# State-space part between the groups of the input projection, and a delta-rule recurrence in two groups of heads

## The chip, the cores and the metric

The kernel runs on one core of a Trainium2 chip. The metric is the device time of one execution in microseconds, smaller is better. The core has TensorE (matmuls, weights loaded separately), VectorE (DVE in the rows), ScalarE (ACT), GpSimd (POOL) and SyncE (SP), which here only issues DMAs. Each engine works its own queue in order; semaphores tie them together.

## The reference

Two layers over 512 rows of width 1024, all in f32. Layer 0 mixes with one input projection whose 2568 columns are u, q, k, v, gate and two logits per head. u goes through a diagonal state-space model (S5, 32 groups of 16 channels, 64 complex states), q, k, v through a short convolution and a gated delta rule with four heads in chunks of 64 rows. Both outputs go through one output projection. Then come cross-attention into 256 memory rows and a SwiGLU; layer 1 has chunked attention in the mixer's place. Cut to the mixer:

```python
proj = rms_norm(x, g) @ ab_w_in
u, q, k, v, gate, a_logit, b_logit = split(proj)
# S5
bu = einsum('bsgc,gpc->bsgp', u, b_bar)
states = scan(lambda s, b: lam_bar * s + b, bu)
y = real(einsum('bsgp,gcp->bsgc', states, c)) + d * u
h = gelu(y); a_out = h * sigmoid(h @ w_glu + b_glu)
# delta rule, per head and chunk c
q, k, v = silu(causal_conv4(q, k, v)); q, k = l2_norm(q), l2_norm(k)
w = u_new[c] - w_k[c] @ state
o = q_g[c] @ state + qk[c] @ w
state = chunk_decay[c] * state + k_tail[c].T @ w
b_out = rms_norm(o) * silu(gate)
x = x + concat(a_out, b_out) @ ab_w_out
```

## The kernel before

Large products are exact in three passes: each operand is split into a rounded high part and a low rest, and product() issues hi x hi, lo x hi and hi x lo (L325 to L327). Weights come in pieces of 1 MB into two raw slots. ScalarE writes w_hi (piece_hi, L293), VectorE w_lo (piece_lo, L297). Both are double-buffered: piece n may be written when piece n-2 has been used, which TensorE tells by panel_used. SyncE loads piece n when w_lo of piece n-2 is there.

**Projection.** 20 groups of 128 columns, each 8 x 3 matmuls of 512 rows (ab_groups_pe), two groups to a piece, ten pieces. Group n goes to PSUM bank n % 8. Groups 0 to 11 are q, k, v: VectorE makes a four-tap convolution (conv_dve, L592 and L594) and ScalarE a silu (silu_act). Groups 12 to 15 are the gate (gate_act), 16 to 19 are u (u_act). The function ab_ahead says which piece the two engines split ahead of group n: piece n // 2 + 2. VectorE also makes the table G in four parts (s5_g_dve, L766 to L768), from values that GpSimd works out (s5_params_pool).

**Between projection and recurrence.** In TensorE's order: logits_pe (L620); gdn_squares_pe (L1070, squared lengths of q and k by one-column products); s5_tables_pe (L785, turns of G into WT, and L791, the products of the padded C with G; ScalarE copies them out, L801 and L803), with logits_turn_pe inside; gates_pe (L1051, L1053, cumulated log decays); s5_states_pe (L844); s5_tm_pe (L815); s5_out_pe (L885, U2 x TM, then L892 and L896 with the carried state); s5_back_pe (L921). VectorE has logits_dve, gates_dve (with a wait for gates_act of ScalarE in the midst), s5_pad_dve (L745 to L749), gates_sums_dve, s5_v_dve (V_re, L738 to L740) beside GpSimd's V_im (L723 to L725), and s5_states_dve (L856 to L873), the scan. u is stored to DRAM and read back in another order (s5_u_sp, L828 and L833). TensorE's second half of U2 x TM waits for s5_xread, the point from which the scan reads PSUM no more.

**Recurrence.** For each of the 8 chunks (rec_pe, rec_dve, rec_act): w_k x state for four heads (L1309), q_g x state (L1314), VectorE's subtraction w (L1333), k_tail x w (L1318), four state updates (L1337), qk x w (L1321). All four heads are one group. Then the outputs are normalized, turned (L1403) and gated (L1369).

Each wait is written out by hand, so the order in the queues is the order in the code; no planner moves anything.

## Time and profile before

| | |
|---|---|
| median of 3 runs | 1783.09 us (1782.56 to 1783.38) |
| profiled execution | 1782.02 us, its span 1780.2 us |
| mean granted clock | 0.982 |
| TensorE busy | 1666.4 us, 94% of the span |
| VectorE, ScalarE, GpSimd busy | 784.6, 611.7 and 229.8 us |
| projection | 24.4 to 133.8 us |
| S5 part and gates, to the turns back | 133.8 to 220.5 us |
| delta-rule preparation and solve | 220.5 to 308.9 us |
| recurrence | 308.9 to 343 us |
| everything behind it | 343 to 1780 us |

The span is the profiled stretch; the time of an execution also holds what lies around it. A busy share says little of a stage; what ends an engine's wait there says more. Matmuls overlap, so the distance between their starts is their cost, not the duration of one.

### The profile page before, as it was taken

How to read it: one execution, taken by the hardware profiler on the slowest of the kernel's cores; microseconds unless marked ns; L12 is line 12 of the kernel's file. 1: busy time of each engine (PE TensorE's matmuls, PEld its weight loads, DVE VectorE, ACT ScalarE, POOL GpSimd, SP SyncE). 2: the span in 40 equal slices, each digit the busy share in tenths (PEclk: the TensorE clock that was granted, in tenths of full speed). 3: DMA queues.
4: the chain of work that ended last, by engine and by line, in shares of the span. 5: the costliest groups of instructions: out<-in, count | busy, mean ns of one | idle time of the engine just before them, and what ended most of it. 6: DMA issues, size and time to landing. Idle time of an engine off the chain costs nothing.

```text
span 1780.2 us, 22547 instructions
## 1 busy us (share of the span) xinstructions
PE 1666.4 (94%) x9358; PEld 1361.6 (76%) x9358; DVE 784.6 (44%) x1011; ACT 611.7 (34%) x991; POOL 229.8 (13%) x305
## 2 busy tenths in 40 slices
PE   6998589989989999999999998889998999999999
PEld 5887568877867888888888886468776878888887
DVE  5752833455452444443224445944443444444222
ACT  5224143245342422222114335634443332233110
POOL 2681223300000111111000000000000011111000
PEclk9996899999999999999999998999999999999999
DMA  6306001124201333332222231203420333333221
GB/s 205 95 24 119 1 8 61 55 95 166 95 24 48 95 95 94 94 94 94 101 97 87 96 122 44 95 24 120 144 68 24 95 88 101 95 94 94 95 95 71
DMA packets 146801, 151.85 MB, mean 85 GB/s; under 512 B 8864, under 2 KB 109344, under 8 KB 146592
## 3 DMA queue, kind: packets, MB, share of 16 engines
q1 hardware_dynamic: 146720, 150.69, 27.8%
q8 instruction: 60, 0.98, 0.2%
q14 instruction: 21, 0.17, 0.0%
HBM read 147.53 MB, written 3.15 MB: 85 GB/s over the span
## 4 chain that ended last, share of the span: by engine, by line
PE 85%; DVE 8%; ACT 3%; issue 2%; DMA 0%; SPq 0%; POOL 0%; ACTq 0%; DVEq 0%
PE ps L325 24%; PE ps L327 23%; PE ps L326 23%; PE ps L1604 2%; PE ps L1627 2%; PE ps L1961 1%; PE ps L955 1%; DVE sb L2031 1%; ACT w_hi L293 1%; PE ps L1070 1%; PE ps L1229 1%; PE ps L417 1%; ACT sb L2003 1%; PE ps L1240 1%; DVE sb L2049 1%
## 5 line engine op out<-in xcount | busy, mean ns | idle before, releaser
L325 PE MATMUL ps<-h_hi,w_hi 128*128 128x512 f32 x864 | 336.9, 390 | 4.0 <-DVE w_lo L1775 3.9
L326 PE MATMUL ps<-h_lo,w_hi 128*128 128x512 f32 x864 | 336.2, 389 | 0.0
L297 DVE TENSOR_TENSOR w_lo<-raw,w_hi 128x2048 fp32r<-128x2048 f32 x70 | 160.5, 2293 | 395.4 <-ACT w_hi L293 395.4
L293 ACT ACTIVATE w_hi<-raw 128x2048 fp32r<-128x2048 f32 x84 | 160.8, 1915 | 421.4 <-PE ps L327 420.8
L327 PE MATMUL ps<-h_hi,w_lo 128*128 128x512 f32 x704 | 273.9, 389 | 0.0
L325 PEld LDWEIGHTS ps<-h_hi,w_hi 128*128 128x128 f32 x864 | 162.2, 188 | 38.7 <-issue 4.7
L326 PEld LDWEIGHTS ps<-h_lo,w_hi 128*128 128x128 f32 x864 | 162.2, 188 | 33.6
L1775 DVE TENSOR_TENSOR w_lo<-raw,w_hi 128x2048 fp32r<-128x2048 f32 x44 | 138.1, 3138 | 53.5 <-ACT w_hi L1757 53.5
L327 PEld LDWEIGHTS ps<-h_hi,w_lo 128*128 128x128 f32 x704 | 132.1, 188 | 27.5
L1757 ACT ACTIVATE w_hi<-raw 128x2048 fp32r<-128x2048 f32 x44 | 84.3, 1916 | 160.9 <-PE ps L327 160.9
L325 PE MATMUL ps<-w_hi,a_hi 128*128 128x512 f32 x352 | 137.3, 390 | 1.7 <-DVE up L1773 1.7
L326 PE MATMUL ps<-w_lo,a_hi 128*128 128x512 f32 x352 | 137.0, 389 | 0.0
L327 PE MATMUL ps<-w_hi,a_lo 128*128 128x512 f32 x352 | 137.0, 389 | 0.0
L1785 POOL CAST a_hi<-up 128x512 f32 x44 | 27.0, 613 | 843.1 <-DVE up L1773 843.1
L325 PE MATMUL ps<-w_hi,h_hi 128*128 128x512 f32 x320 | 124.8, 390 | 2.3 <-DVE h_lo L430 2.3
L327 PE MATMUL ps<-w_hi,h_lo 128*128 128x512 f32 x320 | 124.5, 389 | 0.0
L326 PE MATMUL ps<-w_lo,h_hi 128*128 128x512 f32 x320 | 124.5, 389 | 0.0
L1773 DVE TENSOR_TENSOR up<-up,ps 128x512 f32<-128x512 f32 x44 | 30.3, 688 | 192.4 <-PE ps L327 188.7
L1753 ACT ACTIVATE up<-up 128x512 f32<-128x512 f32 x44 | 27.8, 632 | 152.0 <-DVE up L1769 152.0
L325 PEld LDWEIGHTS ps<-w_hi,a_hi 128*128 128x128 f32 x352 | 66.1, 188 | 16.1 <-DVE up L1773 2.5
L326 PEld LDWEIGHTS ps<-w_lo,a_hi 128*128 128x128 f32 x352 | 66.1, 188 | 13.7
L327 PEld LDWEIGHTS ps<-w_hi,a_lo 128*128 128x128 f32 x352 | 66.1, 188 | 13.7
(369 smaller groups left out, 2684.9 us busy)
## 6 DMA issues: line engine op xcount, KB each, us to landing
raw<-in_f_w_gate SPq DMA_DIRECT2D x44, 512.0 KB, 4.0
raw<-in_f_w_up SPq DMA_DIRECT2D x44, 512.0 KB, 5.2
raw<-in_f_w_down SPq DMA_DIRECT2D x44, 512.0 KB, 4.0
raw<-in_xa_w_kv SPq DMA_DIRECT2D x16, 1024.0 KB, 5.0
raw<-in_c_w_qkv SPq DMA_DIRECT2D x12, 1024.0 KB, 5.0
raw<-in_ab_w_in SPq DMA_DIRECT2D x10, 1024.0 KB, 5.4
raw<-in_xa_w_q SPq DMA_DIRECT2D x8, 1024.0 KB, 5.0
raw<-in_xa_w_out SPq DMA_DIRECT2D x8, 1024.0 KB, 4.9
```

The costliest lines, as they stand in the source:

```text
L293: a.activation(w_hi[:, n % 2, :], raw[n % 2], ACT.Copy).then_inc(sem("w_hi"), 1)
L297: v.tensor_tensor(w_lo(n)[:, n % 2, :], raw[n % 2], w_hi[:, n % 2, :].bitcast(F32), ALU.subtract).then_inc(sem("w_lo"), 1)
L325: pe.matmul(out, a[0], b[0], start=start, stop=False)
L326: pe.matmul(out, a[0], b[1], start=False, stop=False)
L327: return pe.matmul(out, a[1], b[0], start=False, stop=stop)
L1604: ins = pe.matmul(ps[:, 2 * (h % 2) + i // 2, (i % 2) * 256:(i % 2) * 256 + 256], qT[:, 2 * h + d, i * P:(i + 1) * P], xk_T[:, 2 * h + d, ...
L1627: ins = pe.matmul(ps[:, 6 + d, :], xv[:, s, h * XD + d * P:h * XD + (d + 1) * P], pT_x[h % 2][:, s, :], start=(s == 0), stop=(s == 1))
L1753: a.activation(gsil[:, s, :], gsil[:, s, :], ACT.Silu).then_inc(sem(f"f{l}_silu"), 1)
L1757: a.activation(w_hi[:, slot, :], raw[slot], ACT.Copy).then_inc(sem("w_hi"), 1)
L1773: v.tensor_tensor(prod[:, s, :], gsil[:, s, :], ps[:, 2 * s + 1, :], ALU.mult).then_inc(sem(f"f{l}_free"), 1)
L1775: v.tensor_tensor(w_lo(n0)[:, slot, :], raw[slot], w_hi[:, slot, :].bitcast(F32), ALU.subtract).then_inc(sem("w_lo"), 1)
L1785: g.tensor_copy(aT[0][:, at], prod[:, s, :]).then_inc(sem(f"f{l}_ahi"), 1)
```

## The change

Three things are changed.

The projection computes u first (groups 0 to 3), then q, k, v (4 to 15), then the gate (16 to 19), and uses four banks (m % 4) instead of eight. The other four serve the gates and the S5 steps, which TensorE runs between groups: logits behind 3, their turn behind 4, gates_pe behind 7, s5_tables_pe behind 11, s5_tm_pe behind 12, s5_states_pe behind 13. gdn_squares_pe and s5_out_pe stay behind the last group. The first tap of a convolution moves from VectorE to ScalarE (conv_act). VectorE and ScalarE have their S5 and gate steps between convolutions. The store and read-back of u is issued between weight pieces. V_im's second product waits for V_re. gate_act waits for s5_v, since V's scratch lies in gateT.

The scan works in place with three tiles instead of five and puts two products back into PSUM; its count of steps is the same. So the products that share its banks (gdn_squares_pe, second half of U2 x TM) wait for its end (s5_carry).

The recurrence treats heads 0 and 1 and heads 2 and 3 as two groups, with waits of their own. q_g x state goes to the other half of PSUM's rows than w_k x state and is issued between its heads. The gate products at the end (L1369) become eight of half the width, since the output's chunks are swapped in rows.

Cut to its core:

```diff
-        for i, c0 in enumerate((512, 1024, 1536, 2048, 0)):
+        for i, c0 in enumerate((0, 512, 1024, 1536, 2048)):
...
-        w_lo_ab = rounded("w_lo_ab", arena + 7680, 2, PIECE)
+        w_lo_ab = rounded("w_lo_ab", arena + 20416, 2, PIECE)
...
-        def ab_groups_pe(pe, pi):
-            for n in range(4 * pi, 4 * pi + 4):
-                if n % 2 == 0:
-                    w = take_split(pe, f"ab{pi}_{n % 4 // 2}", KT)
-                if n < 8:
-                    ready_T(pe, "n0", n)
+        def ab_groups_pe(pe, first, last):
+            for m in range(first, last + 1):
+                w = take_split(pe, f"ab{m // 4}_{m % 4 // 2}", KT)
+                if m < 4:
+                    ready_T(pe, "n0", m)
+                elif m < 8:
+                    pe.wait_ge(sem("u_s"), m - 3)
                 else:
-                    pe.wait_ge(sem("conv"), n - 7)
+                    pe.wait_ge(sem("conv"), m - 7)
                 for k in range(KT):
-                    if n == 0:
+                    if m == 0:
                         ready_T(pe, "n0", k)
-                    ins = product(pe, ps[:, n % 8, :], of(w, k, slice(n % 2 * P, (n % 2 + 1) * P)), of(hT0, k), k == 0, k == KT - 1)
-                if n % 2 == 0:
+                    ins = product(pe, ps[:, m % 4, :], of(w, k, slice(m % 2 * P, (m % 2 + 1) * P)), of(hT0, k), k == 0, k == KT - 1)
+                if m % 2 == 0:
                     ins.then_inc(sem("ab_mm"), 1)
                 else:
                     ins.then_inc(panel_used, 1)
...
+        def conv_act(a, n):
+
+            ab_wait(a, n + 4)
+            if n >= 2:
+                a.wait_ge(sem("qkv_s"), n - 1)
+            a.activation(conv_y[:, n % 2, :], ps[:, n % 4, :], ACT.Copy, scale=pcol("conv", 3 * 12 + n)).then_inc(sem("conv_0"), 1)
+
         def conv_dve(v, n):
-            ab_wait(v, n)
-            if n >= 2:
-                v.wait_ge(sem("qkv_s"), n - 1)
+            v.wait_ge(sem("conv_0"), after("conv_0", n + 1))
             y = conv_y[:, n % 2, :]
-            b = ps[:, n % 8, :]
-            link(v, v.tensor_scalar(y, b, pcol("conv", 3 * 12 + n), None, ALU.mult), "dve_step")
+            b = ps[:, n % 4, :]
             for s in (1, 2, 3):
...
+        def gate_act(a, f):
+            if f == 0:
+                a.wait_ge(sem("s5_v"), 1)
+            ab_wait(a, f + 16)
+            a.activation(gateT[:, f, :], ps[:, f, :], ACT.Silu).then_inc(sem("gate_s"), 1)
...
-            g.wait_ge(sem("s5_copied"), 10)
+            g.wait_ge(sem("s5_x"), 2)
             cr, ci, vr, vi = s5_v_operands()
-            t1 = reg(base, S5_GP, 8, S5_CH)
             link(g, g.tensor_tensor(V_im, cr, vi, ALU.mult), ch)
-            link(g, g.tensor_tensor(t1, ci, vr, ALU.mult), ch)
-            link(g, g.tensor_tensor(V_im, V_im, t1, ALU.add), "s5_v")
+            g.wait_ge(sem("s5_vre"), 1)
+            link(g, g.tensor_tensor(v_tmp, ci, vr, ALU.mult), ch)
+            link(g, g.tensor_tensor(V_im, V_im, v_tmp, ALU.add), "s5_v")
...
         def s5_tm_pe(pe):
-            pe.wait_ge(sem("u_s"), 4)
+            pe.wait_ge(sem("gcum"), 1)
+            pe.wait_ge(sem("decays"), 3)
             pe.wait_ge(sem("s5_copied"), 10)
...
         def s5_states_pe(pe):
-            pe.wait_ge(sem("s5_copied"), 10)
-            pe.wait_ge(sem("gcum"), 1)
-            pe.wait_ge(sem("decays"), 3)
+            pe.wait_ge(sem("s5_copied"), 10 + 8)
             pe.wait_ge(sem("u_in"), 16 * 8)
...
             pe.wait_ge(sem("s5_copied"), 10 + 8)
             for n in range(S5_G):
                 gp, g2, o = place(n)
+                if n == 0:
+                    pe.wait_ge(sem("gate_s"), 4)
                 if n == S5_GP:
-                    pe.wait_ge(sem("s5_xread"), 1)
+                    pe.wait_ge(sem("s5_carry"), 1)
+                    pe.wait_ge(sem("g_roots"), after("g_roots", 1))
                 pe.matmul(o, U2[:, 2 * gp + g2, :], TM[:, 2 * gp + g2, :], start=(gp % 4 == 0), stop=False, skip_group_check=True)
...
+                if n == 0:
+                    pe.wait_ge(sem("s5_carry"), 1)
                 for i in range(TT):
-                    ins = pe.matmul(ps[:, 3, i * 2 * GH + n:i * 2 * GH + n + 1], sq_T[:, n % 2, i * P:(i + 1) * P], pcol("one"), start=True, stop=True)
+                    ins = pe.matmul(ps[:, 6, i * 2 * GH + n:i * 2 * GH + n + 1], sq_T[:, n % 2, i * P:(i + 1) * P], pcol("one"), start=True, stop=True)
...
-                i, r = c // 2, slice(64 * (c % 2), 64 * (c % 2) + 64)
-                pe.wait_ge(sem("s_new"), 1 + GH * c)
-                if c == 0:
-                    pe.wait_ge(sem("u_c"), 2 * TT)
-                    pe.wait_ge(sem("wk_c"), TT)
+                i, r, ro = c // 2, CHUNKS[c % 2], CHUNKS[1 - c % 2]
+                for g in range(2):
+                    pe.wait_ge(sem("s_new"), 1 + GH * (c - 1) + 2 * g + 2 if c else 1)
+                    if c == 0 and g == 0:
+                        pe.wait_ge(sem("u_c"), 2 * TT)
+                        pe.wait_ge(sem("wk_c"), TT)
+                    if c >= 2 and g == 0:
+                        pe.wait_ge(sem("r_o"), c - 1)
+                    for h in (2 * g, 2 * g + 1):
+                        ins = pe.matmul(ps[r, g, h * P:(h + 1) * P], wk_T[:, i, h, r], state[:, h, :], start=True, stop=True)
+                        if h == 2 * g + 1:
+                            ins.then_inc(sem("r_ws"), 1)
+                        pe.matmul(ps[ro, 2 + c % 2, h * P:(h + 1) * P], q_gT[:, i, h, r], state[:, h, :], start=(h == 0), stop=False,
+                                  skip_group_check=True)
+                for g in range(2):
+                    pe.wait_ge(sem("r_w"), 2 * c + g + 1)
+                    for h in (2 * g, 2 * g + 1):
+                        ins = pe.matmul(ps[:, 4 + g, h * P:(h + 1) * P], k_t[r, i, h, :], w_c[r, c % 2, h * P:(h + 1) * P], start=True, stop=True)
+                    ins.then_inc(sem("r_kw"), 1)
                 for h in range(GH):
-                    ins = pe.matmul(ps[r, c % 2, h * P:(h + 1) * P], wk_T[:, i, h, r], state[:, h, :], start=True, stop=True)
-                ins.then_inc(sem("r_ws"), 1)
-                if c >= 2:
-                    pe.wait_ge(sem("r_o"), c - 1)
-                for h in range(GH):
-                    pe.matmul(ps[r, 2 + c % 2, h * P:(h + 1) * P], q_gT[:, i, h, r], state[:, h, :], start=(h == 0), stop=False,
-                              skip_group_check=True)
-                pe.wait_ge(sem("r_w"), c + 1)
-                for h in range(GH):
-                    ins = pe.matmul(ps[:, 4 + c % 2, h * P:(h + 1) * P], k_t[r, i, h, :], w_c[r, c % 2, h * P:(h + 1) * P], start=True, stop=True)
-                ins.then_inc(sem("r_kw"), 1)
-                for h in range(GH):
-                    ins = pe.matmul(ps[r, 2 + c % 2, h * P:(h + 1) * P], QK_T[r, i, h, :], w_c[r, c % 2, h * P:(h + 1) * P],
+                    ins = pe.matmul(ps[ro, 2 + c % 2, h * P:(h + 1) * P], QK_T[r, i, h, :], w_c[r, c % 2, h * P:(h + 1) * P],
                                     start=False, stop=True, skip_group_check=True)
                 ins.then_inc(sem("r_om"), 1)
...
+                for g in range(2):
+                    v.wait_ge(sem("r_ws"), 2 * c + g + 1)
+                    part = slice(2 * g * P, 2 * (g + 1) * P)
+                    v.tensor_tensor(w_c[r, c % 2, part], flat3(u_n[r, i])[:, part], ps[r, g, part], ALU.subtract).then_inc(sem("r_w"), 1)
                 for h in range(GH):
+                    v.wait_ge(sem("r_kw"), 2 * c + h // 2 + 1)
+                    v.wait_ge(sem("s_new"), 1 + GH * (c - 1) + h + 1 if c else 1)
                     v.scalar_tensor_tensor(state[:, h, :], state[:, h, :], dec[:, c % 2, i * GH + h:i * GH + h + 1],
-                                                ps[:, 4 + c % 2, h * P:(h + 1) * P], ALU.mult, ALU.add).then_inc(sem("s_new"), 1)
+                                                ps[:, 4 + h // 2, h * P:(h + 1) * P], ALU.mult, ALU.add).then_inc(sem("s_new"), 1)
...
-            load_pieces(sp, "ab1_0", "ab4_1")
+            load_pieces(sp, "ab1_0", "ab2_0")
+            s5_u_sp(sp)
+            load_pieces(sp, "ab2_1", "ab4_1")
             load_panel(sp, "glu")
-            s5_u_sp(sp)
...
-            for p in range(4):
-                ab_groups_pe(pe, p)
-            ab_groups_pe(pe, 4)
+            ab_groups_pe(pe, 0, 3)
             logits_pe(pe)
+            ab_groups_pe(pe, 4, 4)
+            logits_turn_pe(pe)
+            ab_groups_pe(pe, 5, 7)
+            gates_pe(pe)
+            ab_groups_pe(pe, 8, 11)
+            s5_tables_pe(pe)
+            ab_groups_pe(pe, 12, 12)
+            s5_tm_pe(pe)
+            ab_groups_pe(pe, 13, 13)
+            s5_states_pe(pe)
+            ab_groups_pe(pe, 14, 19)
             gdn_squares_pe(pe)
-            s5_tables_pe(pe)
-            gates_pe(pe)
-            s5_states_pe(pe)
-            s5_tm_pe(pe)
             s5_out_pe(pe)
...
+            s5_dt_act(a)
             squares_act(a, "n0", x0, sq_junk0, ss2)
             norm_act(a, "n0", TT, hT0, "ab_g", ("ab0_1",))
             a.wait_ge(sem("wab_in"), 16)
             a.activation(w_ab_split[:, :, 0, :], w_ab, ACT.Copy).then_inc(sem("wab_hi"), 1)
             s5_params_act(a)
+            for f in range(4):
+                pieces_hi(a, *ab_ahead(f))
+                u_act(a, f)
             for n in range(12):
-                pieces_hi(a, *ab_ahead(n))
+                pieces_hi(a, *ab_ahead(n + 4))
+                conv_act(a, n)
                 silu_act(a, n)
-            for n in range(12, 16):
-                pieces_hi(a, *ab_ahead(n))
-                gate_act(a, n)
-            for n in range(16, 20):
-                u_act(a, n)
+                if n == 1:
+                    gates_act(a)
+                if n == 4:
+                    gates_decays_act(a)
+                if n == 7:
+                    s5_tables_act(a)
+                    s5_tm_act(a)
+            pieces_hi(a, *ab_ahead(15))
+            for f in range(4):
+                gate_act(a, f)
             gdn_squares_act(a)
-            gates_act(a)
-            s5_tables_act(a)
-            gates_decays_act(a)
             gdn_roots_act(a)
-            s5_tm_act(a)
...
+            for f in range(4):
+                pieces_lo(v, *ab_ahead(f))
+                if f == 1:
+                    s5_rd_dve(v)
+            logits_rows_dve(v)
             for n in range(12):
                 conv_dve(v, n)
-                pieces_lo(v, *ab_ahead(n))
-                if n == 3:
-                    s5_rd_dve(v)
-                if n >= 8:
-                    s5_g_dve(v, n - 8)
-            pieces_lo(v, *ab_ahead(15))
-            logits_rows_dve(v)
-            logits_dve(v)
-            gates_dve(v)
-            s5_pad_dve(v)
+                pieces_lo(v, *ab_ahead(n + 4))
+                if n == 0:
+                    logits_dve(v)
+                    gates_dve(v)
+                if n == 2:
+                    gates_fn_dve(v)
+                if n == 4:
+                    gates_sums_dve(v)
+                if 3 <= n < 7:
+                    s5_g_dve(v, n - 3)
+                if n == 6:
+                    s5_pad_dve(v)
+                if n == 10:
+                    s5_v_dve(v)
+            pieces_lo(v, *ab_ahead(19))
+            s5_states_dve(v)
             gdn_squares_dve(v)
-            gates_sums_dve(v)
-            s5_v_dve(v)
-            s5_states_dve(v)
             gdn_coef_dve(v)
```

## Rows read from the trace of the kernel before

**Rows 1.** Windows: stretch, its length, busy us (instructions) per engine, clock, DMA.

```profile
24.40:133.80 109.40, 109.23 (x483) 90.01 (x482) 72.66 (x78) 33.92 (x39) 77.95 (x154) 1.00 0.24 72
```

**Rows 2.** Timeline, TensorE, 134 to 221: start, us, engine, line, operation, count [idle<-releaser].

```profile
137.55 11.55 PE L1070 MATMUL ps<-params,sb 128*128 128x1 f32 x64
...
163.77 8.99 PE L791 MATMUL ps<-sb 128*128 128x128 f32 x64 [1.62 <-DVE sb L749]
...
174.87 3.95 PE L844 MATMUL ps<-sb 128*64 128x64 f32 x128 [1.11 <-ACT memT L1044]
178.75 3.71 PE L815 MATMUL ps<-sb 128*128 128x128 f32 x32
183.53 3.71 PE L885 MATMUL ps<-sb 128*64 128x128 f32 x32 [1.06 <-ACT sb L822]
200.46 5.76 PE L885 MATMUL ps<-sb 128*64 128x128 f32 x32 [13.23 <-DVE sb L861]
211.87 0.69 PE L892 MATMUL ps<-sb 64*64 64x128 f32 x4 [5.65 <-DVE sb L873]
...
220.48 2.20 PE L921 MATMUL ps<-sb 64*128 64x64 f32 x32
```

**Rows 3.** Windows in the S5 part; the column behind the five engines is the clock.

```profile
142.00:146.00 4.00, 4.00 (x21) 4.00 (x20) 0.00 (x0) 1.53 (x3) 0.00 (x0) 0.50 0.53 85
...
200.00:207.00 7.00, 5.76 (x32) 5.52 (x32) 6.83 (x6) 0.00 (x0) 0.00 (x0) 0.66 0.00 0
```

**Rows 4.** Timeline, ScalarE: a piece of weights, first and last copies of the tables.

```profile
57.42 1.92 ACT L293 ACTIVATE w_hi<-raw 128x2048 fp32r<-128x2048 f32 x1 [2.96 <-PE ps L327]
...
156.99 1.55 ACT L801 ACTIVATE sb<-ps 128x512 f32<-128x512 f32 x3
...
162.19 0.60 ACT L801 ACTIVATE sb<-ps 128x512 f32<-128x512 f32 x1 [0.26 <-PE ps L785]
```

**Rows 5.** Timeline, VectorE, projection and S5 part.

```profile
59.37 2.29 DVE L297 TENSOR_TENSOR w_lo_ab<-raw,w_hi 128x2048 fp32r<-128x2048 f32 x1 [2.29 <-ACT w_hi L293]
...
62.36 2.31 DVE L594 SCALAR_TENSOR_TENSOR sb<-ps,params,sb 128x511 f32<-128x511 f32 x3
...
83.34 1.24 DVE L766 TENSOR_TENSOR sb<-sb 128x1024 f32<-128x1024 f32 x1
...
157.20 0.18 DVE L1020 SCALAR_TENSOR_TENSOR memT<-memT 128x16 f32<-128x16 f32 x1 [3.60 <-ACT memT L1038]
...
159.21 3.47 DVE L745 MEMSET sb<- 128x4096 f32 x1 [0.92 <-DVE memT L1024]
...
174.22 5.13 DVE L738 TENSOR_TENSOR sb<-sb 128x2048 f32<-128x2048 f32 x1
...
191.82 1.23 DVE L856 TENSOR_TENSOR sb<-ps,sb 128x1024 f32<-128x1024 f32 x1
```

**Rows 6.** Timeline, SyncE: u is stored and read back.

```profile
135.15 0.37 SPq L828 DMA_DIRECT2D u_dram<-sb  x1
143.30 5.90 SPq L833 DMA_DIRECT2D sb<-u_dram  x8
```

**Rows 7.** Timeline, GpSimd, the second of its V products.

```profile
177.27 5.79 POOL L724 TENSOR_TENSOR sb<-sb 128x2048 f32<-128x2048 f32 x1
```

**Rows 8.** Chain that ended last, solve's end and a chunk: start us, us, what.

```profile
301.90 1.02 PE ps L1279 x16
...
313.20 1.09 PE ps L1309 x8
314.29 0.87 PE ps L1314 x8
315.16 1.10 PE ps L1318 x8
...
317.46 1.09 PE ps L1309 x8
```

**Rows 9.** Groups by line and shape, 108 to 355 us: busy us, mean ns.

```profile
L1265 DVE TENSOR_TENSOR sb<-sb,ps 128x256 f32<-128x256 f32 x20 | 8.4, 421 | 21.4 <-PE ps L1246 19.3 <-PE ps L1240 1.9
```

More of the change, by code:

```diff
@@ L545, in build_program @@
-        s5_top = -(-s5.at // 8) * 8
+        s5_top = s5.at
+        assert s5_top % 8 == 0 and s5_top + 192 <= arena + 16320
         w_ab_split = rounded("wab_split", s5_top, KT, 2, 2 * GH)
         w_ab = tensor_at("w_ab", s5_top + 128, F32, KT, 2 * GH)
-        t_pool = Space(s5_top + 192, top)(2, 4, S5_COLS)
+        V_re, V_im = reg(arena, S5_GP, 8, S5_CH), reg(arena + 2048, S5_GP, 8, S5_CH)
+        v_tmp = reg(base + 10240, S5_GP, 8, S5_CH)
+        t_a, t_b, t_c = reg(s5_bc_at, S5_GP, S5_C), reg(base + 1024, S5_GP, S5_C), reg(sm_at, S5_GP, S5_C)
@@ L829, in s5_u_sp @@
             sp.wait_ge(sem("u_out"), 16)
-            sp.wait_ge(panel_used, where["ab4_1"] + 1)
-            sp.wait_ge(sem("logit_mm"), 1)
             for l in range(8):
@@ L891, in s5_out_pe @@
                     r = slice(g2 * 64, g2 * 64 + 64)
-                    pe.matmul(o, t_c[r, gp, :], V_re[r, gp, :, :].rearrange("p i c -> p (i c)"), start=False, stop=False, skip_group_check=True)
+                    pe.matmul(o, t_b[r, gp, :], V_re[r, gp, :, :].rearrange("p i c -> p (i c)"), start=False, stop=False, skip_group_check=True)
                 for g2 in range(2):
@@ L1018, in gates_dve, with gates_fn_dve @@
             link(v, v.tensor_tensor(gs["az"], gs["az"], gs["z"], ALU.max), "gate_in")
+        def gates_fn_dve(v):
+            ch = "dve_step"
             v.wait_ge(sem("gate_fn"), 3)
```

135 lines of the change are left out of this document (61 added, 74 removed).

## The prediction

> **What bounds the kernel now.** I read the windows first. The page gives TensorE 94% of the span, but over stages of two kinds. In the input projection (20 groups of 24 matmuls, 24.4 to 133.8 us) TensorE is busy without a gap, 109.2 of 109.4 us, so a group takes 5.45 us; VectorE is busy for 72.7 us of it, ScalarE for 33.9 [rows 1]. There is room there. From 133.8 to 220.5 us the state-space (S5) part and the gates run, and there it is a chain of hand-overs: TensorE alone holds 64 one-column products for 11.6 us, waits 13 us for the scan's reads and is released for the carry products at 211.87 by VectorE; the transposes back start at 220.48 [rows 2]. After such waits the granted clock is low [rows 3]. The recurrence (L1309 on) repeats every 4.26 us, TensorE and VectorE in turn [rows 8]. Everything after it stays as it is. So the change must be judged at two places: when the transposes back start, and how long a chunk of the recurrence takes.
>
> The idea of the change is sound: put 87 us of hand-overs under 109 us of dense matmuls. But TensorE runs in order. A step placed between two groups is hidden only if its inputs are there when TensorE comes to it; otherwise the groups behind wait too. So I walk the four queues.
>
> **The rule that sets the pace.** ScalarE's piece n of the weights (w_hi) may be written only when piece n-2 has been used, and both engines take the piece before the group's own work. In the trace ScalarE waits for TensorE until 57.42, the end of group 5 [rows 4]. In the new order each even convolution n reads group m = n+4 and stands in ScalarE's queue behind the piece that needs group m+1's end. So its chain after that end is: 0.3 to start, w_hi 1.9, conv_act 0.6 (a 512-wide copy, as in rows 4), three taps 2.3, w_lo 2.3 [rows 4, 5]; about 5.5 us to the end of the taps, 7.7 to VectorE's next free moment. What VectorE does for n (gates, tables, V) comes only behind that.
>
> **Step 1, the gates between groups 7 and 8.** The log-decay products need gates_fn_dve, which VectorE does after convolution 2, behind piece 5, which needs group 7's end: exactly where TensorE stands waiting. Groups 0 to 3 end at 46.2, logits 3.7 (133.8 to the start of L1070 at 137.55 before [rows 2]), group 4 at 55.3, the turn 0.5, group 5 at 61.3, group 7 at 72.2. ScalarE is later than that: piece 4 at 63.6, convolution 0 ready at 66.7, logits and gates_dve by 70.3, convolution 1 until 72.6, its silu 73.2, then gates_act with three table loads. From gate input to its answer that took 3.6 us with the first load already done [rows 5]; with one more load, an estimate of 1.3 from that stretch of two loads and four small steps, it ends near 78. Then w_hi 80, conv_act 80.5, taps 82.9, w_lo 85.2, three small steps: 85.9. TensorE waits 72.2 to 85.9, does 1.1 us of work, and group 8 starts at 87.0. Cost: 13.7 us, of which none is hidden.
>
> **The clock.** After the 13 us wait at 187 to 200 the granted clock is a mean 0.66 over 200 to 207, and 32 instructions take 5.76 us that took 3.71 before it [rows 2, 3]. So a restart costs 2.0 us; bounds: 0, if it comes back at once, and 2.5. Groups 8 to 11 thus end at 87.0+21.8+2.0 = 110.8.
>
> **Step 2, the tables between 11 and 12.** They need all four parts of G and the padded C. Part 2 on VectorE: piece 6 opens at group 9's end, 99.9; taps 4 end 105.2, w_lo 107.5, G part 1 (3 x 1.2) 111.5, taps 5, part 2 until 117.4. Then taps 6 119.7, w_lo 122.0, part 3 and a small clearing (0.5, an estimate: 448 columns against the 4096 that take 3.5) 126.2, the padding 130.6, taps 7 132.9 [rows 5]. (The copies' end is where the C products start, 163.77 [rows 2], so padding is 4.4 us.) TensorE may begin transposing at 126.2, but ScalarE takes the results only behind silu 7, 133.5. From its first copy to its last of the eight there are 5.8 us [rows 4]; the C products (9.0 us before, 7 at full clock [rows 2]) start at 138.7 and end at 146.5. TensorE stood free or on table work since 110.8: 35.7 us, for about 16 us of work. Bounds: 33 and 38.
>
> **Step 3, the rest of the groups.** Group 12 to 152.0, the 32 turns of K8 3.7, group 13 161.2, states 4.0 [rows 2], groups 14 and 15 to 176.1. u has long been stored and read back: stored from 50.7, 8.1 us to land, reads issued by 65 [rows 6], needed at 161. Weight piece 5 sits on SyncE behind it, issued at 65 instead of 51 and wanted at 78: hidden, with 5 us left after landing; more than that late would be added to step 1. Piece 9 opens at 176.1: taps 10 181.3, w_lo 183.6, then V.
>
> V on VectorE took 5.13 us for the first of three, from 174.22 to 179.35, with a product of GpSimd's beside it. GpSimd's next began at 177.27, right behind its first; VectorE's ended 2.1 us after that, and GpSimd's 3.7 us after VectorE's [rows 5, 7]. So they took turns, and a VectorE product alone is 2.2 us, a GpSimd one 3.7 to 3.9. In the new order GpSimd's first product is long over and its others wait for V_re: V costs 6.6 us (bound: 17.5, as before, from 174.22 to the scan's first step at 191.82), to 190.4. The Trainium skill, "SBUF — State Buffer", section "SBUF: two separate sides", says the same: VectorE operations with two SBUF inputs and GpSimd operations hold a shared port for a whole instruction. By that rule, the trace agrees, the alternation is what to price.
>
> Taps 11 end at 193; group 19 needs them and starts 0.7 us late, end 198.5. GpSimd does its last two V operations from 190.5 to 198.9 (3.8 each, and 0.8 for the hand-over and the slower sum, an estimate). They hold up the first two-input step of the scan by 3.6 us. The scan work is 20.0 us (191.82 to 211.87 before [rows 2, 5]) and its count of steps is unchanged: it ends at 216.6, where it ended at 211.9 before. TensorE idles 18 us.
>
> **Step 4, behind the scan.** Two things that were done before the scan now stand behind it. The 64 one-column products wait for s5_carry because they share its bank: at the low clock, 0.50 in 142 to 146 [rows 3], one of the eight rounds is 1.7 us, so 13.7 us; at full clock 0.86, 6.9 us. I take the low one, since TensorE comes from 18 us idle. The U2 x TM products (2 x 3.7 us) stand behind them, with 2 us of restart. Then the carry products, 8.6 us before of which 3 at low clock, now 7.1. End: 216.6+13.7+9.4+7.1 = 246.8 against 220.5: 26.3 us later.
>
> **Step 5, the recurrence.** Per chunk four lots of four products, 0.87 us each when packed, plus 0.22 for the first's filling and for the handing on to VectorE [rows 8]. With two groups the state update of heads 0 and 1 runs under the products of 2 and 3: TensorE, not the chain, bounds it. The chain of a group, 0.6 + 0.42 (half-width subtraction, as L1265 [rows 9]) + 0.65 + 0.7, is 2.4 us. TensorE: 3.5 us if all stay one behind another. But the two state products now go to opposite halves of the PSUM rows and alternate. Such alternation is in the trace at L1279: 8 products of the same 128 columns in 1.02 us, where L1314's four take 0.87 (each product is two instructions) [rows 8]. That makes 1.0+0.87+0.87, with handing on 3.0 to 3.1. Gain 8 x 1.17 = 9.3 us; bounds 5 (no pairing) and 11. The Trainium skill, "TensorEngine Tiling (Array Packing)", section "Key Properties", says tiles run in parallel, but that a change of mode drains the array. The number of mode changes per chunk stays at three. If only the draining rule held, the gain would be the 5 us. The eight half-wide gate products at the end cost 8 x 0.42 against 4 x 0.77 [rows 5, 9]: +0.5 with their waits.
>
> **Free or nearly.** The early exp of dt (0.2 us before the squares, which wait for x anyway; if it were not covered, 0.2). Convolution's first tap moves to ScalarE, 12 x 0.6 us, priced in the chain above. In-place scans: same counts.
>
> **The sum.** Profiled execution 1780.2 span + 26.3 - 9.3 + 0.5 = 1797.7; outside the span lie 1.8 us, so 1799.5. The median of the runs is 1.1 above the profiled 1782.02: about 1800.5.
>
> **Rivals.** (a) The forecast: waits at the gates, the tables and behind the scan outweigh the recurrence. 0.66. (b) Faster: the S5 work is hidden after all. It decides on whether VectorE has G's last part and the padding at group 11's end, and the log decays at 7's. Then group 19 ends at 24.4+109+logits and gates 5.4+turns and tables 21+states 4 = 164, the scan 40.5 us after group 15's end (142.2) at 182.7, step 4 30.2 behind it: 213 against 220.5. With the recurrence, -7.5-8.8: 1766. For it: 109 us of cover, and VectorE only two thirds busy there. Against it: the walk, where piece, taps and table stand in one queue. 0.12. (c) Half way: the clock returns at once and the squares run at full clock. It takes 2+1+6.8+2 off the forecast and brings 1788. 0.12; a third of that reaches below 1786.7. (d) Heavier: V takes turns as before, no pairing, the restart is paid at each break: +5+4+3, 1812. 0.10.
>
> **Chances and range.** 0.2% is 3.6 us, about what a measurement of this kernel tells from none. Faster: (b) 0.12 and a little of (c), 0.13. Same: 0.07. Slower: 0.80. Range 1784 to 1815: it leaves out (b) and the far end of (d).
>
> **What the profile would show.** TensorE idle some 14 us before L1051's products with VectorE's gates as releaser (step 1); idle 15 and 5 us around the table transposes, ended by VectorE's G and ScalarE's L801 copies (2); V_re at 2.2 us an instruction (3); idle some 18 us before L1070, then 1.7 us rounds, and the transposes back near 247 (4); chunks of 3.0 us (5). The forecast is wrong if the groups run on without those gaps, or if the one-column products run before the scan's end.

## The result and the profile after

The changed kernel takes 1803.34 us in the median of 4 runs (1800.28 to 1804.17) against 1782.82 us (1782.14 to 1783.38): a ratio of 1.0117, 95% interval 1.0102 to 1.0132. It is slower by some 20.5 us. The forecast was 1800.5. The profiled execution took 1803.12 us, its span is 1801.3 us, its granted clock 0.972 (0.982 before).

The difference of the spans, 21.1 us, can be cut at marks that both traces have, the starts of certain matmuls:

| from mark to mark | before | after | difference |
|---|---|---|---|
| start of the span to the first group | 24.40 | 25.16 | +0.8 |
| to the first turn back (L921, now L922) | 196.08 | 223.14 | +27.1 |
| to the first product of the recurrence | 88.48 | 87.93 | -0.6 |
| to the first product behind it | 34.59 | 27.35 | -7.2 |
| to the end | 1436.65 | 1437.72 | +1.1 |

So the change loses 27 us in the stage that it was to shorten and gains 7 in the recurrence. The waits of TensorE between 24 and 250 us say where the 27 went (the view adds up, for each releaser, how long an engine stood: us in total, times, longest):

```profile
PE ps L1075 <- DVE sb L871: 18.1, 1, 18.1
PE ps L790 <- DVE sb L778: 15.8, 1, 15.8
PE ps L1054 <- DVE sb L1025: 13.1, 1, 13.1
PE ps L790 <- ACT sb L804: 5.8, 1, 5.8
```

Four waits, 52.8 us. In the kernel before, seven waits made 28.1 us up to its turns back (24 to 221 us), of which the two for the scan (13.2 and 5.6) and the one for the table copies (5.3) were the large ones. The first line stands for the wait behind group 19, the second and fourth for the tables, the third for the gates. The timeline of TensorE (columns as in rows 2) gives their places:

```profile
86.42 0.40 PE L1054 MATMUL ps<-sb 64*64 64x16 f32 x4 [13.09 <-DVE sb L1025]
...
88.05 0.77 PE L325 MATMUL ps<-h_hi,w_hi 128*128 128x512 f32 x1
...
136.91 4.36 PE L790 MATMUL ps<-sb 128*128 128x128 f32 x20 [5.76 <-ACT sb L804]
141.11 7.31 PE L796 MATMUL ps<-sb 128*128 128x128 f32 x64
...
217.97 13.79 PE L1075 MATMUL ps<-params,sb 128*128 128x1 f32 x64 [18.06 <-DVE sb L871]
231.69 9.55 PE L886 MATMUL ps<-sb,memT 128*64 128x128 f32 x64
...
248.30 2.20 PE L922 MATMUL ps<-sb 64*128 64x64 f32 x32
```

They answer [rows 2]. The 64 one-column products took 11.55 us before and stood beside ScalarE's and VectorE's work on the gates; now they take 13.79 us behind everything. The windows (columns as in rows 1) answer [rows 1, 3]:

```profile
24.40:133.80 109.40, 77.84 (x337) 62.16 (x335) 57.51 (x73) 39.85 (x50) 62.41 (x144) 0.85 0.38 92
72.00:86.40 14.40, 1.33 (x6) 0.75 (x5) 6.35 (x10) 10.18 (x13) 11.52 (x37) 0.64 0.16 55
86.40:101.40 15.00, 14.98 (x58) 12.44 (x59) 6.19 (x8) 0.63 (x1) 13.19 (x24) 0.77 0.24 70
101.40:126.00 24.60, 11.10 (x49) 8.84 (x48) 21.41 (x21) 10.89 (x14) 8.72 (x6) 0.82 0.16 48
200.00:218.00 18.00, 0.03 (x1) 0.06 (x1) 17.29 (x14) 3.10 (x6) 0.52 (x1) 0.57 0.49 175
218.00:232.00 14.00, 14.00 (x66) 13.98 (x67) 0.19 (x1) 5.06 (x7) 0.00 (x0) 0.50 0.00 1
```

The first line is the stretch of [rows 1], in which TensorE was busy for 109.23 us before; now for 77.84. The third shows the price of a restart: TensorE is busy for 14.98 of 15.00 us, at a mean clock of 0.77. The fourth shows who was late for the tables: VectorE, busy for 21.41 of 24.60 us.

VectorE between the last convolution's piece and the scan's first steps, and GpSimd's sum beside them, answer [rows 5, 7]:

```profile
184.88 2.28 DVE L746 TENSOR_TENSOR sb<-sb 128x2048 f32<-128x2048 f32 x1
...
189.53 2.29 DVE L748 TENSOR_TENSOR sb<-sb 128x2048 f32<-128x2048 f32 x1
...
196.47 5.13 DVE L856 TENSOR_TENSOR sb<-sb 128x1024 f32<-128x1024 f32 x1
```

```profile
195.93 4.59 POOL L734 TENSOR_TENSOR sb<-sb 128x2048 f32<-128x2048 f32 x1
```

V on VectorE is now three times 2.28 us, where the first took 5.13 before. GpSimd's sum (second fence, its own timeline) starts at 195.93, half a microsecond ahead of L856, and L856, an operation of 1.2 us, takes 5.13. By its row GpSimd's ends at 200.52, and L856 at 201.60, 1.08 us later: it runs behind GpSimd's sum and not beside it (the spans of GpSimd's rows are rough).

One chunk of the recurrence, rows of TensorE and VectorE from the timeline of all engines; it answers [rows 8, 9]. L1317 is w_k x state (L1309 before), L1320 q_g x state (L1314), L1325 k_tail x w (L1318), L1328 qk x w (L1321), L1342 the subtraction (L1333):

```profile
339.53 0.32 PE L1317 MATMUL ps<-sb 128*64 128x128 f32 x1
339.54 0.32 PE L1320 MATMUL ps<-sb 128*64 128x128 f32 x1
...
340.22 0.86 DVE L1342 TENSOR_TENSOR sb<-sb,ps 64x256 f32<-64x256 f32 x2 [0.92 <-PE ps L1317]
...
340.70 1.16 PE L1325 MATMUL ps<-sb 64*128 64x128 f32 x8
...
341.78 1.08 PE L1328 MATMUL ps<-sb 64*64 64x128 f32 x8
...
342.80 0.32 PE L1317 MATMUL ps<-sb 128*64 128x128 f32 x1
```

A chunk takes 3.27 us here (339.53 to 342.80) and 3.32 to 3.34 in the five behind it, against 4.26. The products of L1317 and L1320 start in pairs, 0.01 us apart, and the sixteen of them are through in 0.82 us of starts.

### The profile page after: what moved, and what is told of

It is laid out like the page before. It is cut to its first block, busy times and chain, and to the rows that moved or that the text cites. A ratio compares the mean times of both kernels' runs of the same rounds, so it can differ in the third digit from the quotient of the medians.

```text
span 1801.3 us, 22602 instructions
## 1 busy us (share of the span) xinstructions
PE 1663.0 (92%) x9358; PEld 1357.6 (75%) x9358; DVE 774.2 (43%) x1011; ACT 622.7 (35%) x1006; POOL 211.5 (12%) x305
## 4 chain that ended last, share of the span: by engine, by line
PE 86%; DVE 8%; ACT 3%; issue 2%; DMA 0%; SPq 0%; POOL 0%; ACTq 0%; DVEq 0%
PE ps L325 23%; PE ps L327 23%; PE ps L326 23%; PE ps L1640 2%; PE ps L1617 2%; DVE sb L601 1%; PE ps L1974 1%; PE ps L956 1%; PE ps L1075 1%; DVE sb L2044 1%; ACT w_hi L293 1%; DVE w_lo_ab L297 1%; PE ps L1234 1%; PE ps L417 1%; ACT sb L2016 1%
## 5 line engine op out<-in xcount | busy, mean ns | idle before, releaser
L326 PEld LDWEIGHTS ps<-w_lo,a_hi 128*128 128x128 f32 x352 | 66.1, 188 | 13.7
L327 PEld LDWEIGHTS ps<-w_hi,a_lo 128*128 128x128 f32 x352 | 66.1, 188 | 13.7
```

The lines of the kernel that those rows point to most:

```text
L326: pe.matmul(out, a[0], b[1], start=False, stop=False)
L327: return pe.matmul(out, a[1], b[0], start=False, stop=stop)
```

## The experiments

Times are medians; "before" is the kernel before on the same chip, in the same rounds. The medians of before differ from chip to chip (1780.13 to 1782.82), so ratios are compared, and where two kernels differ in one stage, the distance between marks of the table above. The stage from the first group to the first turn back is the same code in the kernel before, in e1_rec_alone and in e9_same_half, and took 196.1, 194.4 and 191.9 us: one trace tells no difference of some 4 us or less there (why is told in the last section). The stretch from the recurrence's start to the end of the span is steadier: 1471.2 us in before, 1471.7 in e2_proj_alone, which has the same recurrence.

**The two halves of the change, each by itself.** The recurrence in two groups in the kernel before (all of the change to rec_pe, rec_dve, rec_act and gout_dve, and nothing else):

```diff
-                for h in range(GH):
-                    ins = pe.matmul(ps[r, c % 2, h * P:(h + 1) * P], wk_T[:, i, h, r], state[:, h, :], start=True, stop=True)
...
+                for g in range(2):
...
+                    for h in (2 * g, 2 * g + 1):
+                        ins = pe.matmul(ps[r, g, h * P:(h + 1) * P], wk_T[:, i, h, r], state[:, h, :], start=True, stop=True)
```

> The kernel before with the recurrence in two groups alone. If the two parts add up, the projection stays as it was and the recurrence gives back what the changed kernel's trace shows, a chunk of 3.3 us in the place of 4.26: -7 us, less 0.5 for the half-wide gate products, so 1776 to 1777 us. If the recurrence's gain came only with the other part, no change.

Measured: 1774.27 us (6 runs) against 1781.76, ratio 0.9962 (0.9947 to 0.9977), 7.5 us faster; a chunk takes 3.32 us. From the recurrence's start to the end of the span 1465.0 us, as in the changed kernel (1465.1), against 1471.2. The gain is real and independent of the rest.

And the changed kernel with the recurrence of before put back, the same diff the other way round:

> The changed kernel with the recurrence of the kernel before: the move of the state-space part alone. Theory: the waits cost some 27 us, so 1810 us. Rival: the loss of 20 us is mostly elsewhere (recurrence, memory layout), then well below 1805.

Measured: 1807.39 us (4 runs), ratio 1.0152 (1.0133 to 1.0171): the new order of the projection alone costs 25 to 27 us. By ratios the two halves are -0.38% and +1.52%, and the whole is +1.17%: they add up. So the question is the 27 us.

**Where the 27 us are: one wait at a time.** Four kernels, each the changed kernel with one thing moved. First the one-column products, put into bank 3 (free when the gates are read) and ahead of the scan's end; ScalarE copies the sums out of PSUM, since VectorE is in the scan, and U2 x TM waits for that copy from its thirteenth product on:

```diff
-                if n == 0:
-                    pe.wait_ge(sem("s5_carry"), 1)
+                if n == 0:
+                    pe.wait_ge(sem("gate_s"), 4)
                 for i in range(TT):
-                    ins = pe.matmul(ps[:, 6, i * 2 * GH + n:i * 2 * GH + n + 1], sq_T[:, n % 2, i * P:(i + 1) * P], pcol("one"), start=True, stop=True)
+                    ins = pe.matmul(ps[:, 3, i * 2 * GH + n:i * 2 * GH + n + 1], sq_T[:, n % 2, i * P:(i + 1) * P], pcol("one"), start=True, stop=True)
```

> The changed kernel with the one-column products back in bank 3 and ahead of the scan's end; ScalarE copies their sums. Theory: they run in the 18 us in which TensorE waits for the scan, and the 13.8 us behind it go, 1790 us (1788 to 1793). Rival: the scan's end stays the last thing and the U2 x TM products take the whole low-clock stretch instead, so at most 8 us are won, 1795 or more.

Measured: 1787.74 us (5 runs), ratio 1.0040 (1.0023 to 1.0057). The products now lie under the scan, and the stage to the first turn back is 208.4 us instead of 223.1. But they take as long as before the move, though TensorE had stood for only 3.27 us; its timeline and two windows of e3_squares:

```profile
201.63 13.81 PE L1076 MATMUL ps<-params,sb 128*128 128x1 f32 x64 [3.27 <-ACT sb L1067]
215.37 10.03 PE L887 MATMUL ps<-sb,memT 128*64 128x128 f32 x64
```

```profile
201.60:206.00 4.40, 4.37 (x21) 4.37 (x21) 4.30 (x4) 1.76 (x3) 0.00 (x0) 0.50 1.02 387
...
211.00:215.40 4.40, 4.40 (x22) 4.38 (x22) 4.19 (x5) 0.63 (x1) 0.00 (x0) 0.50 0.00 0
```

TensorE is busy without a gap for 13.8 us, and the clock stays at its lower level of 1.2 GHz (0.50), at which it was already when they began.

Then the gates three groups later:

```diff
-            ab_groups_pe(pe, 5, 7)
+            ab_groups_pe(pe, 5, 10)
             gates_pe(pe)
-            ab_groups_pe(pe, 8, 11)
+            ab_groups_pe(pe, 11, 11)
```

> The changed kernel with the gate products behind group 10 instead of 7. Theory: the 14 us wait between groups 7 and 8 goes, group 11 ends some 14 us earlier, and since VectorE's chain to the tables is then bounded by its own work, 12 of them arrive: 1791 us. Rival: the wait only moves to the tables, since VectorE has the same list to work off before them: 1800 or more.

Measured: 1795.55 us (4 runs), ratio 1.0081 (1.0061 to 1.0101); before is 1781.67. The wait at the gates is gone and the one at the tables has grown (waits of TensorE):

```profile
PE ps L790 <- DVE sb L778: 22.7, 1, 22.7
```

Of the 13.1 us saved, 6.9 stand again at the next wait (15.8 became 22.7): TensorE comes to the tables sooner, and VectorE's answer for them does not come sooner by as much. A wait of 1.5 us for a piece of weights is new. The stage is 7.3 us shorter; I had expected 12.

The convolution's first tap ahead of the weights' piece on ScalarE:

```diff
-                pieces_hi(a, *ab_ahead(n + 4))
                 conv_act(a, n)
+                pieces_hi(a, *ab_ahead(n + 4))
```

> The changed kernel with ScalarE's conv_act ahead of the weight piece, so that an even convolution no longer waits for the next group's end. If that rule sets the pace, gates and tables are ready 6 and 11 us earlier: 1792 us (1789 to 1796). If VectorE's list alone sets it, under 3 us: 1800 or more.

Measured: 1794.56 us (4 runs), ratio 1.0082 (1.0063 to 1.0101). The gates' wait fell from 13.09 to 8.25 us, the tables' wait, as long as before, ended at 121.42 instead of 128.32, and the wait for the scan's end fell from 18.1 to 15.6:

```profile
80.70 0.40 PE L1054 MATMUL ps<-sb 64*64 64x16 f32 x4 [8.25 <-DVE sb L1025]
```

So the place of the piece in ScalarE's queue is a cause by itself: it takes the convolution's answer out of the piece's wait for the group after next. And G's four parts two convolutions earlier, the padding one:

```diff
-                if 3 <= n < 7:
-                    s5_g_dve(v, n - 3)
-                if n == 6:
+                if 1 <= n < 5:
+                    s5_g_dve(v, n - 1)
+                if n == 5:
                     s5_pad_dve(v)
```

> The changed kernel with the four parts of G at convolutions 1 to 4 and the padding at 5, instead of 3 to 6 and 6. They fill VectorE's idle stretches; silu 7 and with it the table copies come 9 us earlier: 1794 us. Rival: the tables' other inputs come as late as before, no change.

Measured: 1796.49 us (4 runs), ratio 1.0091 (1.0073 to 1.0109). VectorE now answers early, and the wait passes to ScalarE, whose copies stand behind silu 7:

```profile
114.23 2.27 PE L790 MATMUL ps<-sb 128*128 128x128 f32 x12 [3.56 <-DVE sb L778]
129.35 4.53 PE L790 MATMUL ps<-sb 128*128 128x128 f32 x20 [12.85 <-ACT sb L804]
```

15.8 + 5.8 us of waiting became 3.6 + 12.9: 5.2 us less, the stage 4.8 us shorter. Of the four moves, two (the gates later, G earlier) give only a part of the wait they remove, since the next one comes forward; the first tap's place, which makes every convolution earlier, gives more than it takes from the gates' wait (10.0 us of the stage in this trace, of the fastest of its four runs). By the ratios, against 1.0117 of the changed kernel, the four are worth 13.7, 6.4, 6.2 and 4.6 us. The last is the least certain: its interval and that of the changed kernel meet (1.0073 to 1.0109, 1.0102 to 1.0132), and what speaks for it is that the wait for G went.

**All of them together.** e6_all has the four moves and V one convolution earlier (s5_v_dve behind convolution 9 instead of 10):

> All four moves (squares ahead of the scan's end, gate products behind group 10, conv_act ahead of the piece, G and padding early) and V at convolution 9 instead of 10. By the walk of the queues the tables end 22 us earlier, the scan some 30, and the squares are hidden: 1761 us (1755 to 1770), under both kernels. If the waits are not the cause of the loss, it stays above 1783.

Measured: 1764.00 us (4 runs) against 1781.67, ratio 0.9911 (0.9893 to 0.9929): 17.7 us faster than before and, by the ratios, 37 us faster than the changed kernel. Its stage is 183.7 us. What V's place gave of this was not run by itself. The four moves one at a time make 31 us by the ratios, so each pays alone too, though less than the wait it removes in two of them. What is left there is the 12.89 us wait for ScalarE's table copies, so e10_sooner also moves these behind silu 5, and K8's turns right behind the tables:

```diff
-                if n == 7:
+                if n == 5:
                     s5_tables_act(a)
                     s5_tm_act(a)
...
             s5_tables_pe(pe)
-            ab_groups_pe(pe, 12, 12)
             s5_tm_pe(pe)
-            ab_groups_pe(pe, 13, 13)
+            ab_groups_pe(pe, 12, 13)
```

> All moves together, and ScalarE takes the table copies behind silu 5 instead of 7, with the turns of K8 right behind the tables. In the combined run TensorE still waited 12.9 us for those copies. If that wait is the next to end last, group 13 ends 11 us earlier and with it the scan: 1753 us (1750 to 1758). Rival: ScalarE, held at the copies, is late with convolutions 6 and 7 and their weight pieces, and the wait comes back in front of groups 14 and 15: 1762 us or more.

Measured: 1752.11 us (4 runs) against 1780.13, ratio 0.9843 (0.9827 to 0.9858): 28 us faster than before, the fastest kernel of this study. Its waits of TensorE between 24 and 215 us:

```profile
PE ps L790 <- DVE sb L778: 4.7, 1, 4.7
...
PE ps L1076 <- ACT sb L1067: 1.2, 1, 1.2
...
```

The 52.8 us of waiting in the changed kernel are 7.6 us in this one up to the turns back, and the stage went from 223.1 to 171.7 us, 51 us less. The idea of the change holds once each step's inputs are there when TensorE comes to it.

**The one-column products between dense groups.** Would they take 6.9 us, at the upper clock, if TensorE came to them from matmuls without a gap? e11_between is e10_sooner with them between groups 13 and 14, in bank 7:

```diff
             ab_groups_pe(pe, 12, 13)
+            gdn_squares_pe(pe)
+            pe.wait_ge(sem("g_roots"), after("g_roots", 1))
             s5_states_pe(pe)
             ab_groups_pe(pe, 14, 19)
-            gdn_squares_pe(pe)
```

> The last combination, with the one-column products taken between groups 13 and 14, straight behind dense matmuls, in a bank of their own. Two theories of their 13.8 us. If it is the idle time ahead of them that halves the clock, they run at 2.4 GHz now and take 6.9 us, and the stretch behind the scan loses 6 to 8 us: 1746 us, clock 1.00 over them. If such products let the clock fall by themselves, as in the kernel before where they followed dense work and it fell from 1.00 to 0.50 within 5 us, they take 10 to 13 us here and the groups behind start slow: 1750 to 1754 us, no gain.

Measured: 1753.91 us (4 runs) against 1780.35, ratio 0.9845 (0.9824 to 0.9865), no gain over e10_sooner. Its timeline of TensorE and its windows:

```profile
130.21 0.39 PE L327 MATMUL ps<-h_hi,w_lo_ab 128*128 128x512 f32 x1
130.44 10.76 PE L1076 MATMUL ps<-params,sb 128*128 128x1 f32 x64
141.48 6.56 PE L844 MATMUL ps<-memT,sb 128*64 128x64 f32 x128 [0.29 <-ACT sb L1069]
```

```profile
126.00:131.00 5.00, 5.00 (x27) 4.22 (x26) 1.98 (x3) 1.78 (x3) 0.00 (x0) 1.00 0.66 210
131.00:136.00 5.00, 5.00 (x37) 5.00 (x36) 0.00 (x0) 2.52 (x4) 0.00 (x0) 0.76 0.00 0
136.00:141.00 5.00, 5.00 (x25) 5.00 (x24) 0.00 (x0) 1.26 (x2) 0.00 (x0) 0.50 0.00 0
```

The clock is 1.00 until the products start, a mean 0.76 over the next window and 0.50 after it, with TensorE busy all the time. The states behind them (L844) then take 6.56 us instead of 3.95. So no idle time is needed for the clock to fall under these products. Idle time ahead of them does make them slower, since they then begin at the lower level; behind a wait of 1.21 us they took 11.66 us in e10_sooner, and 13.8 in every trace with 3.3 us or more:

```profile
168.00 11.66 PE L1076 MATMUL ps<-params,sb 128*128 128x1 f32 x64 [1.21 <-ACT sb L1067]
```

No place that was tried gives the 6.9 us, so they may as well stand under a wait that TensorE has anyway, as under the scan in e3_squares.

**What makes the recurrence faster.** The prediction put the gain on two things, the two groups and the two state products in opposite halves of PSUM's rows, issued in turns. e7_unpaired is e1_rec_alone with both w_k products of a group ahead of both q_g products, halves unchanged:

```diff
                     for h in (2 * g, 2 * g + 1):
                         ins = pe.matmul(ps[r, g, h * P:(h + 1) * P], wk_T[:, i, h, r], state[:, h, :], start=True, stop=True)
                         if h == 2 * g + 1:
                             ins.then_inc(sem("r_ws"), 1)
+                    for h in (2 * g, 2 * g + 1):
                         pe.matmul(ps[ro, 2 + c % 2, h * P:(h + 1) * P], q_gT[:, i, h, r], state[:, h, :], start=(h == 0), stop=False,
```

> As the recurrence alone, but the q_g products of a group are issued behind both w_k products, not between them, on the same halves of PSUM's rows. If the alternation of halves makes the gain of a chunk, part of it goes: a chunk of some 3.7 us, 1780 us. If the gain is only that state updates run under the other group's products, the same time as with alternation, 1776 us.

Measured: 1773.75 us (6 runs) against 1781.76, ratio 0.9959 (0.9945 to 0.9973), no other than e1_rec_alone. TensorE of e7_unpaired (L1312 is w_k, L1316 q_g):

```profile
313.14 0.32 PE L1312 MATMUL ps<-sb 128*64 128x128 f32 x1
313.15 0.32 PE L1316 MATMUL ps<-sb 128*64 128x128 f32 x1
313.30 0.27 PE L1312 MATMUL ps<-sb 128*64 128x128 f32 x1
313.31 0.27 PE L1316 MATMUL ps<-sb 128*64 128x128 f32 x1
```

Each product is two instructions, so four of L1312 are issued ahead of the first of L1316; they start in pairs all the same. The order inside a group does nothing, and this part of my expectation missed. e9_same_half then leaves the two groups as they are but lets q_g write the same half as w_k (the gate products at the end are as before):

```diff
-                i, r, ro = c // 2, CHUNKS[c % 2], CHUNKS[1 - c % 2]
+                i, r, ro = c // 2, CHUNKS[c % 2], CHUNKS[c % 2]
```

> The kernel before with the recurrence in two groups, but both state products on the same half of PSUM's rows. The former run showed that the order within a group does not matter, so what is left is the halves. If they run beside one another only because they go to different halves, w_k and q_g products take 1.8 us instead of 0.9 and a chunk some 4.0 us: 1779 to 1780 us, most of the gain gone. If the halves do nothing, 1774 us as before.

Measured: 1776.88 us (12 runs) against 1780.13, ratio 0.9987 (0.9975 to 0.9999). TensorE of e9_same_half:

```profile
312.27 0.43 PE L1312 MATMUL ps<-sb 128*64 128x128 f32 x2
312.54 0.38 PE L1315 MATMUL ps<-sb 128*64 128x128 f32 x2
...
314.16 1.15 PE L1320 MATMUL ps<-sb 64*128 64x128 f32 x8
...
316.26 0.43 PE L1312 MATMUL ps<-sb 128*64 128x128 f32 x2
```

A chunk takes 3.99 us. The sixteen state products, one behind another, reach L1320 after 1.89 us, where it was 1.22 in e1_rec_alone (312.86 to 314.08): 0.67 us, which is the whole difference of the chunks (3.99 to 3.32). So of 0.94 us gained per chunk 0.67 come from the halves and 0.27 from the two groups. The kernel before shows where the 0.27 lie:

```profile
315.09 1.16 PE L1318 MATMUL ps<-sb 64*128 64x128 f32 x8
316.17 1.08 PE L1321 MATMUL ps<-sb 64*64 64x128 f32 x8
317.46 1.09 PE L1309 MATMUL ps<-sb 128*64 128x128 f32 x8 [0.20 <-DVE sb L1337]
```

Its state products take 1.89 us too (313.20 to 315.09) and k_tail x w 1.08, as in e9_same_half. From qk x w to the next chunk it takes 1.29 us, waiting for the last state update (L1337), where e9_same_half takes 1.01. The median of e9_same_half lies less than 8 x 0.67 = 5.4 us above that of e1_rec_alone (0.25% by the ratios, 4.4 us), and from the recurrence's start to the span's end it is 1468.4 against 1465.0. That this kernel has no half-wide gate products accounts for part of it; the rest is open, as is why it is faster than the 1779 to 1780 us that I expected.

## Why the prediction was right, and where it was off

The sign, the range and the mechanism held: the waits at the gates, around the tables and behind the scan are all there, with the releasers it named, and the recurrence gave part of it back. The forecast span was 1797.7, the measured one is 1801.3. By steps, with the 0.8 us by which this execution's first group started later (25.16 against 24.40) taken off where times are compared:

- **That start.** The prediction took 24.4 for granted. The traces of this study with the changed kernel's head have it between 23.58 (e2_proj_alone) and 25.16, so the 0.8 us belong to this execution and not to the change.
- **Step 1, the gates.** Forecast: TensorE waits 13.7 us until 85.9 and group 8 starts at 87.0. Measured: 13.09 us, 85.7 and 87.3. The walk through ScalarE's queue was right to 0.3 us. e4_gates10 and e5_conv_first confirm both sides of it: a later place removes the wait, an earlier answer shortens it.
- **The clock.** This term was mis-sized. The window from 86.4 to 101.4 us, in which TensorE is never idle, has a mean clock of 0.77, so 15 x 0.23 = 3.4 us were lost at the gates' restart, where the sum had 2.0 with a bound of 2.5. The 2.0 came from 32 instructions behind the scan [rows 2, 3] and was that restart's whole price: the clock was back before they ended. A window of the kernel before, then one of the changed kernel:

```profile
205.00:206.20 1.20, 1.20 (x12) 0.98 (x9) 1.17 (x2) 0.00 (x0) 0.00 (x0) 1.00 0.00 0
```

```profile
93.00:94.00 1.00, 1.00 (x6) 0.82 (x5) 0.00 (x0) 0.00 (x0) 0.86 (x2) 0.91 0.00 0
```

  There TensorE worked at the lower level for some 4 us (from 200.46; the window 204 to 205 has a mean of 0.65), here for near 7 (from 86.42; the window 92 to 93 still has 0.50). What a restart costs differs, and the price of one did not hold for the other. Behind the scan it did: the 64 products of U2 x TM took 9.48 us for 2 x 3.7 at full clock, 2.1 us more, where the prediction had 2.
- **Step 2, the tables.** Forecast: VectorE done at 126.2, ScalarE's copies from 133.5, C products done at 146.5. Measured, less 0.8: 127.6, 135.5, 147.7. The lateness starts with that of the clock, which shifts group 9's end and with it piece 6. The stage stood on table work or free for about the 36 us that were forecast.
- **Step 3, V and the scan.** Forecast 2.2 us for each V product of VectorE, measured 2.28 to 2.29; taps 11 done at 193, measured 193.2; the scan held up 3.6 us by GpSimd, measured 3.9 (L856 took 5.13 instead of 1.2); scan done at 216.6, measured 217.1. The rule that the prediction weighed here is from the Trainium skill, "SBUF — State Buffer", section "SBUF: two separate sides": a VectorE operation with two SBUF inputs and one of GpSimd exclude each other for a whole instruction. The trace agrees: L856 ends 1.08 us behind GpSimd's L734, about the 1.2 us that it takes alone.
- **Step 4.** Forecast 18 us idle, then 13.7, 9.4 and 7.1; measured 18.06 and, from start to start, 13.72, 9.48 and 7.13. The turns back stand at 247.5 instead of 246.8. But the reason given for 13.7, "since TensorE comes from 18 us idle", is only half of it. The idle time explains that they begin at 0.50; that they stay there, and that they would have come to it in any case, is due to the products: e11_between shows it behind dense matmuls, and [rows 2, 3] had shown it, since the 64 of them came right behind the projection there and still ran at 0.50 from 142 us on. So for the squares at full clock, 6.9 us, which rival (c) asked for, no trace has an example; the least is 8.88 us (last section).
- **Step 5, the recurrence.** This is the largest miss. Forecast 9.3 us, measured 7.2 (34.59 to 27.35). The chunk takes 3.27 to 3.34 us and not 3.0 to 3.1. The sum "1.0+0.87+0.87", 2.74, left some 0.3 for all the handing on, and 0.53 are needed. The state products take 1.17 for 1.0, since TensorE still waits for VectorE behind them: the half-width subtraction (L1342) starts 0.69 us behind the first state product and L1325 follows 0.48 us later, 0.35 after the last state product was issued. And the two later lots take 1.08 and 1.02 us to the next kind's first start (340.70 to 341.78 to 342.80), each priced at 0.87. For the first of them the kernel before had the price: k_tail x w took 1.08 us there as well (1.10 in [rows 8]). The Trainium skill, "TensorEngine Tiling (Array Packing)", section "Key Properties", says that tiles run in parallel and that a change of mode drains the engine. The trace shows the first by the paired starts. Whether the 0.15 to 0.2 us beyond 0.87 in each of these lots is such a drain no run here separates.
- **Behind it.** The half-wide gate products were put at +0.5. The stretch from the first product behind the recurrence to the end is 1.1 us longer, the eight products 3.4 us in all against 2.9 for the four; how much of the rest is variation is open.

The sum was thus off by 0.8 for the start, 0.8 for the S5 stage (27.1 for 26.3), -0.6 between it and the recurrence, 2.1 for the recurrence and 0.6 behind it: 3.7, which is the 3.6 us of the spans (1801.3 for 1797.7) with rounding. Rival (b), faster, asked that VectorE's G and the log decays be ready when TensorE comes to them. e6_all and e10_sooner come near to it (the log decays are ready there, and 4.7 us of the wait for G are left) and are faster than before; in the order of the change neither was ready. Rival (d) had no share but in the restart: V did not take turns as before, and the products of the halves do run together.

## What to carry to other kernels

A step placed between dense groups on an in-order engine costs the time by which its latest input is late, so walk the queues of all the engines that feed it up to that point; taking one wait away can uncover the next, so a single move may pay less than the wait it removes, and the feeding steps are best moved together. Keep work whose answer is awaited ahead, in its queue, of work that waits for a buffer. Put products that must run slowly anyway under a wait that stands anyway.

## What the runs showed of the hardware

- One-column products let TensorE's clock fall although it is busy without a gap (e11_between), and where they begin at 0.50 it stays there for all 13.8 us of them (e3_squares). From the upper level 64 of them took 10.76 us in e11_between, and the 128 small products behind them took 2.6 us more than at full clock. How soon the clock falls differs from execution to execution of the same code. The timelines of TensorE in e1_rec_alone and in e9_same_half, for the line that took 11.55 us in [rows 2]:

```profile
137.14 9.98 PE L1070 MATMUL ps<-params,sb 128*128 128x1 f32 x64
```

```profile
137.15 8.88 PE L1070 MATMUL ps<-params,sb 128*128 128x1 f32 x64
```

  That is most of why the same stage took 196.1, 194.4 and 191.9 us in before and these two.
- Products of 64 output rows that write different halves of PSUM's rows run side by side even if four of one kind are issued ahead of the first of the other (e7_unpaired); on the same half the sixteen take 1.89 us instead of 1.22 (e9_same_half).
